# A two-branch encoder block on one core: one matmul per decay level for both token tiles, with the second tile's sources in backward order

## What was changed

In tile 1 all sources (keys, their decays, the values) are put in backward order. For each level the early halves of tile 0 then lie in one half of the stationary operand's columns and the early halves of tile 1, backward, in the other, so that one matmul with 128 moving columns serves both tiles. The masks of tile 1 are backward tables, built once with shuffles across partitions; the two level matmuls with neighbours and the diagonal are now 192 columns wide, one for each tile. All level matmuls stand at k = 8. The values of tile 1 are turned backward in partitions by four shuffles a group (`i_back`), before which ScalarE writes them to `turn_h`. The groups of the recurrence are all written out on TensorE, ScalarE and VectorE. In the diff, lines that only remove the loop on an engine (`with hinted(...)` to `for g in range(2, GROUPS)`) are shown once.

```diff
 SEEN = P + CHUNK
-FIRST = 4
-LAST = P // 2 + FIRST
+LAST = P // 2 + P
+BACK_AT = [P // 2 // m - 1 for m in HALVES]
+BACK = list(range(31, -1, -1))
...
 T_MEAN = T_ID + P
+T_BACK = T_MEAN
...
 Y_FROM = 4
+I_BACK = {14: [0], 16: [1], 20: [2], 31: [3]}
...
         decay, q = at(region_base, "decay", [P, L_X + 1, SEQ])
-        lev_m, q = at(q, "lev_m", [P, NL, P])
+        lev_m, q = at(q, "lev_m", [P, NL + 1, P])
...
         kf, q = at(q, "kf", [P, SEQ])
-        gl, q = at(q, "gl", [P, SEQ])
-        kn = gl
+        gl, _ = at(q, "gl", [P, SEQ])
...
+        def level_out(i):
+            if i == 0:
+                return mis[:, 0:P]
+            return lev[:, (i - 1) * P:i * P]
         def level_scores(t, i):
-            half = P // 2
-            if i == 0:
-                o = mis[:, t * half:(t + 1) * half]
-            elif i in INNER:
-                o = lev[:, t * 512 + (i - 1) * half:t * 512 + i * half]
-            else:
-                o = last_scores(t)[:, 0:P // 2]
-            return o.rearrange("p (c m) -> p c m", m=HALVES[i])
+            o = level_out(i) if i < NL - 1 else last_scores(t)[:, 0:P // 2]
+            half = P // 2 if i < NL - 1 else 0
+            return o[:, t * half:t * half + P // 2].rearrange("p (c m) -> p c m", m=HALVES[i])
+        def halves(ap, i):
+            return ap.rearrange("p (c two m) -> p c two m", two=2, m=HALVES[i])
         def late_half(ap, i):
-            return ap.rearrange("p (c two m) -> p c two m", two=2, m=HALVES[i])[:, :, 1, :]
-        def early(i):
-            return slice(0, max(P - HALVES[i] + (i > 0), WIDE))
-        def own_table(i):
-            return tab[:, T_LEV + i * P // 2:T_LEV + (i + 1) * P // 2].rearrange("p (c m) -> p c m", m=HALVES[i])
-        def diag_at(m):
-            return tab[:, T_DIAG:T_DIAG + P].rearrange("p (c w) -> p c w", w=2 * m)[:, :, m]
-        first_rows = tab[:, T_DIAG:T_DIAG + P].rearrange("p (c w) -> p c w", w=CHUNK)[:, :, 0]
+            return halves(ap, i)[:, :, 1, :]
+        def own_table(t, i):
+            if t == 0:
+                return tab[:, T_LEV + i * P // 2:T_LEV + (i + 1) * P // 2].rearrange("p (c m) -> p c m", m=HALVES[i])
+            m = HALVES[i]
+            blocks = tab[:, T_BACK + BACK_AT[i]:T_BACK + BACK_AT[i] + P // 2 // m]
+            return blocks.unsqueeze(2).broadcast_to([P, P // 2 // m, m])
         def last_scores(t):
-            return lev[:, t * 512 + len(INNER) * P // 2:t * 512 + len(INNER) * P // 2 + LAST]
+            return lev[:, len(INNER) * P + t * LAST:len(INNER) * P + (t + 1) * LAST]
+        diag_tables = [tab[:, T_ID:T_ID + P], tab[:, T_DIAG:T_DIAG + P]]
+        def backward(ap):
+            return ap[:, SEQ - 1:P - 1:-1]
...
-            def levels(t):
-                tok = slice(t * P, (t + 1) * P)
-                for i in INNER:
-                    nc.tensor.matmul(level_scores(t, i)[early(i)], decay[:, i - 1, tok][:, early(i)],
-                                     qd[:, i - 1, t * P // 2:(t + 1) * P // 2].rearrange("p (c m) -> p c m", m=HALVES[i]),
-                                     start=True, stop=True)
-                nc.tensor.matmul(last_scores(t), kn[:, tok], qn[:, t, :], start=True, stop=True).then_inc(levels_done, 1)
...
                                      start=True, stop=True).then_inc(cross_done, 1)
+                    nc.tensor.matmul(level_out(0).rearrange("p (c m) -> p c m", m=CHUNK), decay[:, L_END, 0:P],
+                                     late_half(g_view, 0), start=True, stop=True)
+                    for i in INNER:
+                        nc.tensor.matmul(level_out(i), decay[:, i - 1, 0:P], qd[:, i - 1, :], start=True, stop=True)
                     for t in range(TT):
-                        nc.tensor.matmul(level_scores(t, 0)[early(0)], decay[:, L_END, t * P:(t + 1) * P][:, early(0)],
-                                         late_half(decay[:, L_G, t * P:(t + 1) * P], 0), start=True, stop=True)
-                    levels(0)
-                if k == 10:
-                    levels(1)
+                        m = nc.tensor.matmul(last_scores(t), kf[:, t * P:(t + 1) * P], qn[:, t, :], start=True, stop=True)
+                    m.then_inc(levels_done, 1)
                 if k == 20:
-                    pe.wait_ge(i_copied, groups)
+                    pe.wait_ge(i_turned, groups)
...
-            def hgrn_epilogue(b, par, n_end, slot, g):
+            def hgrn_epilogue(b, par, n_end, slot, g, first=False):
...
                     act.wait_ge(pe_done, n_end)
-                    scaled(rows(slot + 2), par, ACT.Copy).then_inc(i_copied, 1)
+                    act.wait_ge(q_turned, g + 1)
+                    for t, to in enumerate((rows(slot + 2)[:, 0, :], turn_h[:, 1, :])):
+                        m = nc.scalar.activation(to, acc[:, par, t * BLK:(t + 1) * BLK], ACT.Copy, scale=small[:, 8 + t:9 + t])
+                    m.then_inc(i_copied, 1)
...
                 elif b == 0:
+                    if not first:
+                        act.wait_ge(i_turned, g)
...
                             pb = (b - 1) % 4
-                            hgrn_epilogue(pb, pb % 2, n(b * KT), slot if b else prev_slot, g)
+                            hgrn_epilogue(pb, pb % 2, n(b * KT), slot if b else prev_slot, g, first)
...
                     dve.wait_ge(fg_done, hd(1))
-                    nc.vector.tensor_scalar(kf[:, :], fg[:, :], -1.0, 1.0, ALU.mult, ALU.add).then_inc(kf_done, 1)
+                    nc.vector.tensor_scalar(kf[:, 0:P], fg[:, 0:P], -1.0, 1.0, ALU.mult, ALU.add)
+                    nc.vector.tensor_scalar(kf[:, P:SEQ], backward(fg[:, :]), -1.0, 1.0, ALU.mult, ALU.add).then_inc(kf_done, 1)
...
             def hgrn_side(k, hd, z_count, slot, b, last=False):
...
-                    dve.wait_ge(kf_done, hd(1))
-                    kp, fp, np_ = (v.rearrange("p (c two) -> p c two", two=2) for v in (kf[:, :], fg[:, :], kn[:, :]))
-                    nc.vector.tensor_copy(np_[:, :, 1], kp[:, :, 1])
-                    nc.vector.tensor_tensor(np_[:, :, 0], kp[:, :, 0], fp[:, :, 1], ALU.mult).then_inc(kn_done, 1)
-                    dve.wait_ge(kn_done, hd(1))
-                    k0, n0 = (v.rearrange("p (c w) -> p c w", w=CHUNK)[:, :, 0] for v in (kf[:, :], kn[:, :]))
-                    nc.vector.tensor_copy(n0, k0)
+                    dve.wait_ge(q_ready, z_count)
+                    qh = heads(slot + 1)[:, b, :]
+                    qt, ft = (v.rearrange("p (t c two) -> p t c two", t=TT, two=2) for v in (qh, fg[:, :]))
+                    nc.vector.tensor_tensor(qn[:, :, 0:P // 2], qt[:, :, :, 1], ft[:, :, :, 1], ALU.mult)
+                    nc.vector.tensor_copy(qn[:, :, P // 2:LAST], qh.rearrange("p (t c) -> p t c", t=TT))
...
                     if k == 1:
-                        dve.wait_ge(q_ready, z_count)
+                        dve.wait_ge(kf_done, hd(1))
...
                         dve.wait_ge(late_mul, hd(0) * len(INNER) + (k - 1))
-                        m = HALVES[k - 1]
-                        dv, kv = (v.rearrange("p (c w) -> p c w", w=2 * m)[:, :, 0:m + 1] for v in (decay[:, k - 2, :], kf[:, :]))
-                        nc.vector.tensor_tensor(dv, dv, kv, ALU.mult)
+                        own, back = decay[:, k - 2, 0:P], backward(decay[:, k - 2, :])
+                        for t, src in enumerate((own, back)):
+                            nc.vector.tensor_tensor(halves(own, k - 1)[:, :, t, :], halves(src, k - 1)[:, :, t, :],
+                                                    halves(kf[:, t * P:(t + 1) * P], k - 1)[:, :, t, :], ALU.mult)
...
                     if k == 7:
-                        nc.vector.tensor_copy(qn[:, :, 0:P // 2], qh.rearrange("p (t c two) -> p t c two", t=TT, two=2)[:, :, :, 1])
-                        qc, fc = (v.rearrange("p (t c w) -> p t c w", t=TT, w=CHUNK) for v in (qh, fg[:, :]))
-                        nc.vector.tensor_copy(qn[:, :, P // 2:P // 2 + 2], qc[:, :, :, 0])
-                        nc.vector.tensor_tensor(qn[:, :, P // 2 + 2:LAST], qc[:, :, :, 1], fc[:, :, :, 1], ALU.mult)
...
                         nc.vector.tensor_tensor(late_half(g_view, 0), late_half(g_view, 0), late_half(qh, 0), ALU.mult)
-                        nc.vector.tensor_tensor(decay[:, L_END, :], decay[:, L_END, :], kf[:, :], ALU.mult).then_inc(dec_mul, 1)
+                        own, back = decay[:, L_END, 0:P], backward(decay[:, L_END, :])
+                        for t, src in enumerate((own, back)):
+                            part = slice(t * CHUNK, (t + 1) * CHUNK)
+                            m = nc.vector.tensor_tensor(own[:, part], src[:, part], kf[:, t * P:(t + 1) * P][:, part], ALU.mult)
+                        m.then_inc(dec_mul, 1)
...
                     t = (k - 13) // 4
-                    dve.wait_ge(own_set, NL)
+                    dve.wait_ge(own_set, NL + 1)
...
                         dve.wait_ge(att_done, hd(0) * 2 + t)
```

(47 more changed lines are left out.)

## What the kernel has to compute

```python
D_MODEL, SEQ, CHUNK = 4096, 256, 64            # 16 recurrence heads of 128 x 128
...
proj = jnp.einsum('bsd,dn->bsn', h, w_in[l])
qa, ka, va, za, qb, fb, ib, zb, ga, gb = jnp.split(proj, SPLIT_POINTS, axis=-1)
...
def hgrn2_chunkwise(q, f, i, lb):
    qf = jax.nn.silu(q)
    fg = lb + (1.0 - lb) * jax.nn.sigmoid(f)
    kf = 1.0 - fg
    gf = jnp.log(fg)
    ...
    def step(state, xs):                       # one chunk of 64 tokens
        qc, kc, gc, vc = xs
        G = jnp.cumsum(gc, axis=2)
        diff = G[:, :, :, None, :] - G[:, :, None, :, :]
        decay = jnp.exp(jnp.where(causal[:, :, None], diff, -jnp.inf))
        attn = jnp.einsum('bhtk,bhsk,bhtsk->bhts', qc, kc, decay)
        o = (jnp.einsum('bhts,bhsv->bhtv', attn, vc)
             + jnp.einsum('bhtk,bhkv->bhtv', qc * jnp.exp(G), state))
        G_last = G[:, :, -1:, :]
        state = (jnp.exp(G_last[:, :, 0, :])[..., None] * state
                 + jnp.einsum('bhsk,bhsv->bhkv', kc * jnp.exp(G_last - G), vc))
        return state, o
```

## Where the time went without the edit

| | before |
|---|---|
| measured time, median of 3 | 2644.27 us (2643.98 to 2644.58) |
| profiled execution: its span | 2644.1 us |
| TensorE matmuls (PE), busy | 2629.8 us, 99% of the span |
| VectorE (DVE), busy | 1822.0 us, 69% |
| ScalarE (ACT), busy | 1441.0 us, 54% |
| share of PE in the chain that ended last | 99% |
| PE / DVE / ACT busy in 392 to 566 us (recurrence stage) | 174.0 / 144.0 / 111.6 us of 174 |
| PE / DVE / ACT busy in 1436 to 1610 us (merge stage) | 174.0 / 98.9 / 84.9 us of 174 |
| TensorE clock granted in 392 to 566 us | 1.00 |
| one undisturbed k step, first L444 to first L444 | 405.61 to 406.97 us |
| the k step behind the level matmuls of tile 1 | 207.70 to 209.18 us |

### Profiler output for the unedited kernel

How to read it: one execution, slowest core, us unless ns; L and a number is a source line. 1 busy time by engine, 2 the same in 40 slices (tenths; PEclk the granted TensorE clock), 3 DMA queues, 4 the chain that set the end, 5 groups by cost and what they waited for, 6 DMA issues and landing times.

```text
span 2644.1 us, 39629 instructions
## 1 busy us (share of the span) xinstructions
PE 2629.8 (99%) x12009; PEld 2185.2 (83%) x12009; DVE 1822.0 (69%) x3719; ACT 1441.0 (54%) x2405; POOL 0.2 (0%) x4
## 2 busy tenths in 40 slices
PE   9999999999999999999999999999999999999998
PEld 8888888888888888888888888888888888888886
DVE  6667887887887788878765656565656565755555
ACT  6555656656666555555554444444454544554544
POOL 0000000000000000000000000000000000000000
PEclk9999999999999999999999999999999999999999
DMA  7666666656666656566566666666666666666666
GB/s 252 196 193 175 175 179 180 179 164 179 180 175 176 182 173 186 176 182 180 173 198 197 191 193 192 194 191 194 194 191 191 197 190 193 198 224 205 214 208 206
DMA packets 258942, 503.45 MB, mean 190 GB/s; under 512 B 15552, under 2 KB 15760, under 8 KB 258832
## 3 DMA queue, kind: packets, MB, share of 16 engines
q1 hardware_dynamic: 258608, 502.02, 62.9%
q10 hardware_dynamic: 224, 0.03, 0.0%
HBM read 497.80 MB, written 4.19 MB: 190 GB/s over the span
## 4 chain that ended last, share of the span: by engine, by line
PE 99%; DVE 0%; ACT 0%; DMA 0%; issue 0%; ACTq 0%; SPq 0%; DVEq 0%
PE acc L444 32%; PE acc L448 32%; PE acc L445 32%; PE lev L457 1%; PE lev L460 0%; PE lev L497 0%; PE mis L471 0%; PE outp L505 0%; DMA x_in<-in_x_dram 0%; PE acc L640 0%; PE acc L637 0%; PE acc L636 0%; PE outp L506 0%; PE outp L483 0%; PE outp L507 0%; PE outp L482 0%
## 5 line engine op out<-in xcount | busy, mean ns | idle before, releaser
L959 DVE TENSOR_TENSOR w_lo<-raw,w_hi 128x512 fp32r<-128x512 f32 x1824 | 1251.0, 690 | 746.8 <-ACT w_hi L661 739.3
L661 ACT ACTIVATE w_hi<-raw 128x512 fp32r<-128x512 f32 x1824 | 1143.0, 631 | 1133.6 <-PE acc L448 1115.0
L444 PE MATMUL acc<-w_hi,h_hi 128*128 128x512 f32 x3184 | 1252.1, 393 | 2.3 <-issue 2.1
L445 PE MATMUL acc<-w_hi,h_lo 128*128 128x512 f32 x3184 | 1240.9, 390 | 0.0
L448 PE MATMUL acc<-w_lo,h_hi 128*128 128x512 f32 x3184 | 981.5, 389 | 0.2
L448 PEld LDWEIGHTS acc<-w_lo,h_hi 128*128 128x128 f32 x3184 | 597.7, 188 | 127.4 <-DVE w_lo L959 1.2
L444 PEld LDWEIGHTS acc<-w_hi,h_hi 128*128 128x128 f32 x3184 | 598.3, 188 | 124.2 <-issue 3.2
L445 PEld LDWEIGHTS acc<-w_hi,h_lo 128*128 128x128 f32 x3184 | 598.5, 188 | 121.0
L444 PE MATMUL acc<-w_hi,a_hi 128*128 128x512 f32 x256 | 99.6, 389 | 0.0
L445 PE MATMUL acc<-w_hi,a_lo 128*128 128x512 f32 x256 | 99.6, 389 | 0.0
L444 PE MATMUL acc<-w_hi,b_hi 128*128 128x512 f32 x256 | 99.6, 389 | 0.0
(11 more groups left out here) (178 smaller groups left out, 1161.4 us busy)
## 6 DMA issues: line engine op xcount, KB each, us to landing
raw<-in_w_in_dram SPq DMA_DIRECT2D x672, 512.0 KB, 3.8
raw<-in_w_out_dram SPq DMA_DIRECT2D x128, 512.0 KB, 3.7
raw<-in_w_up_attn_dram SPq DMA_DIRECT2D x64, 512.0 KB, 3.6
raw<-in_w_up_hgrn_dram SPq DMA_DIRECT2D x64, 512.0 KB, 3.6
xr<-in_x_dram SPq DMA_DIRECT2D x8, 512.0 KB, 4.4
out_dram<-xr SPq DMA_DIRECT2D x6, 512.0 KB, 3.6
x_in<-in_x_dram SPq DMA_DIRECT2D x2, 1024.0 KB, 9.3
fgain<-in_final_norm_gain_dram SPq DMA_DIRECT2D x8, 256.0 KB, 5.5
```

Of the source, the lines that this page charges most:

```text
L444: nc.tensor.matmul(o, l_hi[:, kt, tok], w_hi[:, s, :], start=kt == 0, stop=False)
L445: nc.tensor.matmul(o, l_lo[:, kt, tok], w_hi[:, s, :], start=False, stop=False)
L661: nc.scalar.activation(w_hi[:, k % RING, :], raw[:, (k // 2) % RING, k % 2, :], ACT.Copy).then_inc(hi_ready, 1)
L959: nc.vector.tensor_tensor(w_lo[:, k % RING, :], raw[:, (k // 2) % RING, k % 2, :], w_hi[:, k % RING, :].bitcast(F32), ALU.subtract).then_i ...
```

## Forecast, written ahead of the run

The prediction took TensorE to bound the recurrence stage: 1.1 us a head over 16 heads, 17.6 us, plus 1.85 us at the loop's back edge, about 19.5 us saved, with VectorE's added work covered by slack. Forecast 2625 us, range 2621 to 2635.

## Timing with the edit

New time over old: 0.9943, so faster.

| | before | after |
|---|---|---|
| measured time, median of 5 | 2644.58 us (2643.98 to 2645.04) | 2629.70 us (2629.36 to 2630.30) |
| ratio after / before, 95% interval | | 0.9943 (0.9932 to 0.9954) |
| profiled execution: its span | 2644.1 us | 2627.6 us |
| span in the timed executions | 2642.4 us (median of 13) | 2627.6 to 2628.5 us |

The change makes the kernel 14.9 us faster, 0.56%. The two profiled executions differ by more, 16.5 us: the one of before, with a span of 2644.1 us, is longer than any of the 13 timed ones (2641.1 to 2643.9 us).

What follows compares the result with a forecast made beforehand.

Steps and rivals of the forecast that it cites:

- TensorE sets the time: Recurrence stage: TensorE is busy nearly without a gap; what counts is how long its level matmuls push the projection back.
- A pass saved is 0.098 us, 1.1 us a head net: Level matmuls: 28 passes a head become 16; 12 x 0.098 saved, less 0.2, plus 0.12; 17.6 us over 16 heads.
- Wider moving operands: Inner level matmuls: a 128-column pass is recorded no longer than a 68-column one, so widening should be free.
- Leaving the projection's stream once less: Level matmuls in one place instead of two: one disturbed projection step fewer, 0.12 us a head.
- the four wide last passes: Last level's matmuls, widened to 192 columns: about 0.05 us more for each pass, 0.2 us a head.
- The back edge of the loop, 1.85 us: Recurrence loop at the third side group: writing it out removes 1.85 us without work.
- VectorE keeps 0.7 us of slack at step 20: Fullest block, residue of step 20: of 2.2 us of slack before TensorE wants it, about 1.5 us used.
- VectorE's other added work: VectorE's backward halves, wider reduction and mask: an estimated 0.5 to 1 us more a head.
- The sum: Whole kernel: matmul saving of 17.6 us plus the loop's back edge, about 19.5 us.
- The other side: Shuffles or reversed reads cost twice the estimate; every head stalls TensorE 1.5 us more than saved: 2668 us; slower, chance 0.06.

## Afterwards

### Why the prediction was right in direction and range, and where its steps missed

The kernel became 14.9 us faster (2644.58 to 2629.70 us, ratio 0.9943, interval 0.9932 to 0.9954). The main cause is that TensorE, which was idle in this stage only at the loop's back edge, runs 12 fp32 passes fewer for each of 16 heads: a block of 32 k steps with a head became 0.94 us shorter (47.41 to 46.47 us) wherever nothing else disturbed it, 15.0 us for the 16 blocks. The other terms, wins and losses of 2 to 3 us, nearly cancel.

**TensorE sets the time.** Right. It was busy 99% of the span before and 100% after, and the blocks shrink by what its instructions save. That VectorE grew by 23 us of busy time cost nothing except where it ran out of slack.

**A pass saved is 0.098 us, 1.1 us a head net.** Right in mechanism, 0.94 us measured; three sizes in it were off.
- Wider moving operands were called free, since rows of 68 and 128 columns show the same duration (276 and 272 ns). With the inner level matmuls of the kernel before widened from 64 to 128 columns a block grew by 0.09 us, 0.005 us a pass: small, but not free. The two rows compared were both of matmuls with a full stationary operand of 128 columns; the level matmuls with 97 columns of it and 64 moving ones are recorded with 241 ns. Overlapping records hide what a pass costs.
- The stationary operand was not looked at. Before, level matmuls loaded 96 to 127 columns of it, after all load 128. With the full width given to the kernel before, a block grew by 0.25 us for 24 passes, 0.01 us a pass. The Trainium skill, "TensorE: Matmul & The Clock Gate", section "Part 2: What happens when you issue a matmul", says that the time of loading the stationary operand scales with its column count; the load rows here agree in direction, 164 ns for 97 columns and 192 ns for 128, 17% more time for 32% more columns. The change has 12 such passes left, by the mean of this run about 0.12 us a block.
- Leaving the projection's stream once less was priced at 0.12 us. With all level matmuls of the kernel before gathered in one place a block shrank by 0.05 us.

The starts of the matmuls in one block bear this out. The forecast of 1.1 us had 1.18 us for the passes saved, 0.2 us against it for the four wide last passes and 0.12 us for the place. In the trace the 24 narrow passes took 2.31 us and the 12 wide ones that replace them take 1.34, so 0.97 us are saved and not 1.18; of the 0.21 us between them 0.12 us are the load, 0.06 us the moving columns of the same 12 passes, and the rest is that a narrow pass averages 0.096 us and not 0.098. The four last passes, now 192 columns wide, grew from 0.40 to 0.52 us, 0.03 us a pass and not 0.05. The disturbed projection steps cost 0.07 us less than before, and not 0.12. Together that is 0.92 us, by the blocks 0.94.

**The back edge of the loop, 1.85 us.** The prediction added one idle time of 1.85 us, seen in one trace where the loop turns back. Missed as a fixed amount. The profiled execution of before lost 3.8 us around it: 1.85 us idle, and then TensorE matmuls 0.43 us apart instead of 0.23 us, at a granted clock of 0.57 between 571 and 575 us, nearer the lower of its two levels (1.2 GHz) than the upper. Three other executions of kernels with the loop on all three engines lost 1.8 to 2.2 us, with the clock at full in those that idled 1.9 us. With the loop put back into the changed kernel on TensorE alone the loss was 0.2 us in the trace and 0.85 us by the median times (2630.55 against 2629.70 us). And with nothing but the loop written out the kernel took 2643.72 us against 2644.24 us, a difference of 0.5 us that the interval (0.9989 to 1.0008) cannot tell from none: the gap had gone, but 1.7 us were lost later, in the attention loop. Reading one gap off one trace and taking it for what every execution pays was the step that failed. The Trainium skill, "Runtime: NRT & Kernel Launch", section "Instruction fetch mechanics", says that a taken branch to a target outside the fetched window stalls the engine until it is fetched. The gap before the first matmul of the loop's second pass, in which TensorE waited for nothing that the profile shows, would fit that; the loop on TensorE alone, which takes the same kind of branch and shows no gap in its trace, does not. What decides between a gap and none was not settled.

**VectorE keeps 0.7 us of slack at step 20.** Wrong. In the fullest block VectorE finished the residue of step 20, the low part of the weights, 2.2 us before TensorE wanted it, and the forecast had 1.5 us of that used. In fact 2.8 us were wanted, 1.7 by two shuffles and 1.1 by the rest, and TensorE waited: the step took 0.63 us longer and the next 0.11 us, 0.74 us in each of three blocks, 2.2 us. Two shuffles stand before step 20, each 0.85 us from start to start (0.73 us and the load of its mask) and not the 0.6 us of the estimate; each of the two reductions takes about 0.24 us longer, and TensorE gives 0.94 us less time. VectorE's other added work was estimated well: of its 22.8 us more of busy time 11.6 are shuffles, which leaves 0.7 us a head, within the 0.5 to 1 us of the forecast. VectorE, late from its 1.19 us wait at k = 13 on, was busy without a gap until step 20. With the first three shuffles of a group moved behind step 20 the residue had 1.1 us of slack, the stalls vanished, the blocks were 46.47 us, and the kernel took 2627.63 us, 0.9937 of before. ScalarE's new wait at k = 12 was unchanged in that run, so it is not enough by itself. In the last block with a head another 0.45 us was lost in two steps. There VectorE, without a gap in its work and with the turns of the attention's q on top, finished a residue at 929.41 us and TensorE took it at 929.47, later than it could have; no run takes this apart further.

**The sum.** 15.0 us of matmuls less 2.2 and 0.45 us of waits is 12.4 us. The remaining 2.5 us of the measured 14.9 are what, by the traces, two loops lose less. Against the kernel before with nothing but its recurrence loop written out, which took 2643.72 us, the changed kernel is 14.0 us faster. The traces of the two differ by 12.4 us in the 16 blocks with a head and by 1.7 us in the attention loop behind them, which the change does not touch and where three traces with the change lose nothing (at most 0.06 us). All five traces of the other kernels lose there, 0.6 to 1.3 us with the recurrence loop in place and 1.7 us with it written out. Why the attention loop runs without a loss in the changed kernel was not tested. So the 1.85 us that the forecast took for the back edge came near the 2.5 us by luck: the write-out alone is worth 0.5 us, inside the noise, and the rest, by the traces, came from a loop that the forecast does not name. The forecast of 19.5 us was 4.6 us too high: 2.6 us on the matmuls, 2.7 us on waits that it held for covered, and 0.7 us too low on the loops.

**The other side.** The prediction's way to a slower kernel was shuffles or reversed reads at twice their estimate, with 1.5 us more of waiting than saving in every head. That would be about 2.4 us of waiting a block; it was 0.74 us in three blocks of sixteen and 0.45 us in one. A shuffle cost 0.85 us and not 1.2, and reversed reads cost nothing extra: the keys of 128 columns took 228 ns forward and 220 ns backward.

### What to carry to other kernels

Where the bounding engine is saturated, count what it issues and price each pass from start to start in a cluster, not from overlapping durations; and look at both operands, as filling up the stationary one cost twice as much a pass here as doubling the moving one. When work is moved off the bounding engine to a helper, sum the helper's work over the few steps ahead of its fullest hand-over, including the time that the bounding engine no longer gives it, and place new work behind that point: here moving three shuffles by a few steps gave 2 us. A gap in one trace is one sample; before it enters a sum, ask whether every execution pays it, and compare the span of the trace with the timed ones.

### What the runs showed of the hardware that was not expected

- The same gap of 1.9 us of TensorE was followed by a granted clock of 0.57 in one execution (for 4 us, which lost about 1.6 us against the other trace) and by 1.00 in another.
- A shuffle of 32 x 512 fp32 took 0.73 us on VectorE and 0.85 us from start to start with its mask load, against 0.436 us for a transposition of 32 x 256, half as many elements.
- A weight load of 128 columns instead of 96 to 127 slowed an fp32 pass by 0.01 us, doubling the moving columns from 64 to 128 by 0.005 us.
- Around the back edge of a loop that stood on three engines, four traces lost 1.8, 2.2, 2.2 and 3.8 us; one with the loop on TensorE alone lost 0.2 us.
